# Expert rounds of a two-layer encoder: token rows by indirect DMA through a DRAM scratch instead of PE's gather and scatter

### What does this kernel compute?

```python
def moe_swiglu(h, router, w_gate, w_up, w_down):
    b, s, d = h.shape
    t = h.reshape(b * s, d)
    logits = (t @ router).astype(jnp.float32)
    top_val, top_idx = lax.top_k(logits, TOP_K)
    top_w = jax.nn.softmax(top_val, axis=-1)
    gates = jnp.sum(jax.nn.one_hot(top_idx, N_EXPERTS, dtype=jnp.float32) * top_w[..., None], axis=1)
    out = jnp.zeros((b * s, d), jnp.float32)
    for e in range(N_EXPERTS):
        out = out + gates[:, e:e + 1] * swiglu(t, w_gate[e], w_up[e], w_down[e]).astype(jnp.float32)
    return out.astype(h.dtype).reshape(b, s, d)
```

### What does the change do?

Two scratch tensors in DRAM are new. The normalised activations are stored in h_rows once. In each round two small matmuls and a few operations of DVE turn the one-hot matrix into a list of row numbers, one for each partition; an indirect DMA of the POOL queue fetches these 128 rows of 4 KB into xrow, and PE turns them with eight transposes. The round's result is copied to ysb by ACT and stored by an indirect DMA into y_rows, whose row is the token's number, plus 256 for its second expert; free slots go to spare rows. Four transfers fill y_rows with zeros before. The last round keeps the old way back (one scatter of eight matmuls). During the last round y_rows is read back, and DVE adds it to x with the two gates. h_hi, h_lo, gate_of and each round's y_hi, y_lo and place are gone. The row lists are made in the middle of a round for the next one (ROWS_AT = 3). The core of the diff:

```diff
+        h_rows = nc.dram_tensor("h_rows", (SEQ, D), F32, kind="Internal").ap()
+        y_rows = nc.dram_tensor("y_rows", (2 * SEQ + P, D), F32, kind="Internal").ap()
...
+            sp.wait_ge(y_saved, last_round * 16 + 16)
+            for c in range(TC):
+                sp.dma_start(yin[c][:, :, :], y_rows[0:2 * SEQ, :].rearrange("(r c p) d -> p c r d", r=2, p=P)[:, c]).then_inc(y_in[c], 16)
...
+            for c in range(TC):
+                pool.wait_ge(hg_ready, c + 1)
+                pool.dma_start(h_rows[c * P:(c + 1) * P, :], xn[:, c, :]).then_inc(h_saved, 16)
+            pool.memset(ysb[:, :], 0.0).then_inc(ysb_ready, 2)
...
+            def fetch_rows(rnd, first=False):
+
+                pool.wait_ge(rows_ready, rnd + 1)
+                if not first:
+                    pool.wait_ge(turned_ready, rnd * 2)
+                    pool.wait_ge(ticked, rnd * 2)
+                    pool.tensor_tensor(tick[:, :], C("ones")[:, 0:1], C("ones")[:, 0:1], ALU.mult).then_inc(ticked, 1)
+                pool.indirect_dma_start(xrow[:, :], None, h_rows, bass.IndirectOffsetOnAxis(ap=xrow_at[:, 0:1], axis=0)).then_inc(gathered, 16)
+
+            def save_rows(done):
+
+                pool.wait_ge(ysb_ready, done * 2 + 2)
+                pool.wait_ge(ticked, done * 2 + 1)
+                pool.tensor_tensor(tick[:, :], C("ones")[:, 0:1], C("ones")[:, 0:1], ALU.mult).then_inc(ticked, 1)
+                pool.indirect_dma_start(y_rows, bass.IndirectOffsetOnAxis(ap=yrow_now[:, 0:1], axis=0), ysb[:, :], None).then_inc(y_saved, 16)
+
+            pool.wait_ge(h_saved, 32)
+            fetch_rows(0, True)
+            pool.wait_ge(ysb_ready, 2)
+            for c in range(4):
+                pool.dma_start(y_rows[c * P:(c + 1) * P, :], ysb[:, :]).then_inc(y_zeroed, 16)
...
+            last_round = pool.value_load(info[0:1, 0:1], min_val=NE - 1, max_val=ROUNDS - 1)
+            with pool.Fori(0, last_round) as rnd:
+                save_rows(rnd)
+                fetch_rows(rnd + 1)
+            save_rows(last_round)
...
-            def gather(rnd):
-
-                pe.wait_ge(pick_ready, rnd * 4 + 4)
...
-                pe.wait_ge(place_ready, rnd + 1)
+            def slot_rows(rnd):
+
+                pe.wait_ge(pick_ready, rnd * 3 + 3)
+                for c in range(TC):
+                    last = mm(B[7][:, 0:2], pickr[:, c, :], sel[:, c, :], start=(c == 0), stop=(c == TC - 1))
+                last.then_inc(rows_made, 1)
+
+            def turn_rows(rnd):
+
+                pe.wait_ge(gathered, rnd * 16 + 16)
+                for b in range(2):
+                    for k in range(4 * b, 4 * b + 4):
+                        last = tr(B[4 + b][:, (k % 4) * P:(k % 4 + 1) * P], xrow[:, k * P:(k + 1) * P], ident)
+                    last.then_inc(turned_ready, 1)
+
+            def scatter():
+
+                pe.wait_ge(y_ready, 2)
+                pe.wait_ge(place_ready, 1)
                 for c in range(TC):
                     for half in range(2):
                         mm(B[4 + 2 * c + half][:, :], place[:, c, :], y_hi[:, half * 512:(half + 1) * 512], start=True, stop=False)
                         mm(B[4 + 2 * c + half][:, :], place[:, c, :], y_lo[:, half * 512:(half + 1) * 512], start=False, stop=True).then_inc(scattered, 1)
 
-            pe.wait_ge(h_hi_ready, 2)
-            pe.wait_ge(h_lo_ready, 2)
-            gather(0)
+            slot_rows(0)
+            turn_rows(0)
             pe.wait_ge(route_ready, 1)
...
@@ -864,24 +920,28 @@
                     n += 2
                     if j:
                         transpose_hidden(j - 1)
-                    else:
-                        scatter(rnd)
                     project(B[3 + 2 * (j % 2)], n)
                     n += 2
-                    if j == 0:
-
-                        pe.wait_ge(added, rnd * 4 + 4)
+                    if j == 1 and final:
+                        pe.wait_ge(place_pick, 2)
                         for c in range(TC):
                             last = tr(B[7][:, c * P:(c + 1) * P], pick[:, c, :], ident)
                         last.then_inc(placeT_done, 1)
-                    else:
+                    if j == ROWS_AT and not final:
+                        slot_rows(rnd + 1)
+                    if j:
                         if j == JB - 1:
-                            gather(rnd + 1)
+                            if not final:
+                                turn_rows(rnd + 1)
                             transpose_hidden(j)
                         project_down(j - 1, n)
                         n += 2
                 project_down(JB - 1, n)
-            scatter(rounds)
+
+            with pe.Fori(0, last_round) as rnd:
+                expert(rnd, False)
+            expert(last_round, True)
+            scatter()
...
                     if n == U_EXP + 1:
                         act.wait_ge(multiplied, (rnd + 1) * U_EXP + U_DENSE)
-                        result_out()
+                        act.wait_ge(y_saved, rnd * 16 + 16)
+                        for half in range(2):
+                            A(ysb[:, half * 512:(half + 1) * 512], B[half][:, :], ACT.Copy).then_inc(ysb_ready, 1)
...
+            with act.Fori(0, last_round) as rnd:
+                expert(rnd, False)
+            expert(last_round, True)
+            act.wait_ge(multiplied, last_round * U_EXP + U_DENSE + U_EXP)
+            for half in range(2):
+                A(y_hi[:, half * 512:(half + 1) * 512], B[half][:, :], ACT.Copy).then_inc(y_hi_ready, 1)
...
             def picks(rnd):
 
                 for c in range(TC):
-                    col = slot_of[:, bass.ds(rnd, 1), c]
-                    V.tensor_scalar(pick[:, c, :], C("slot"), col, None, ALU.is_equal).then_inc(pick_ready, 1)
-                    V.tensor_scalar(pickr[:, c, :], C("slot"), col, None, ALU.is_equal).then_inc(pick_ready, 1)
+                    V.tensor_scalar(pickr[:, c, :], C("slot"), slot_of[:, bass.ds(rnd, 1), c], None, ALU.is_equal).then_inc(pick_ready, 1)
+                V.tensor_scalar(sel[:, :, 1:2], row_of[:, bass.ds(rnd, 1), :].rearrange("p r c -> p c r"), 1.0, None, ALU.add).then_inc(pick_ready, 1)
+
+            def rows_out(rnd, first_time=False):
+
+                dve.wait_ge(rows_made, rnd + 1)
+                V.tensor_copy(xrow_at[:, :], B[7][:, 0:1])
+                V.tensor_scalar(unpicked[:, :], B[7][:, 1:2], 0.5, C("spare_row"), ALU.is_lt, ALU.mult).then_inc(row_steps, 1)
+                if not first_time:
+                    dve.wait_ge(y_saved, rnd * 16)
+                V.tensor_copy(yrow_now[:, :], yrow_next[:, :]).then_inc(row_steps, 1)
+                dve.wait_ge(row_steps, rnd * 2 + 2)
+                V.scalar_tensor_tensor(yrow_next[:, :], unpicked[:, :], -1.0, B[7][:, 1:2], ALU.add, ALU.add).then_inc(rows_ready, 1)
...
+            chain(V.scalar_tensor_tensor(row_of[:, 0:NE, :].rearrange("p r c -> p c r"), second[:, :, :], float(SEQ),
+                                         C("tok").unsqueeze(2).broadcast_to([P, TC, NE]), ALU.mult, ALU.add))
             dve.wait_ge(slots_ready, 1)
             picks(0)
+            rows_out(0, True)
...
-                    if n == UP_END(JB - 1):
-                        dve.wait_ge(placeT_done, rnd + 1)
+                    if n == SPLIT and final:
+                        for c in range(TC):
+                            V.tensor_scalar(pick[:, c, :], C("slot"), slot_of[:, bass.ds(rnd, 1), c], None, ALU.is_equal).then_inc(place_pick, 1)
+                        chain(V.tensor_scalar(gate_end[:, :].unsqueeze(1), row_of[:, bass.ds(rnd, 1), :], SEQ - 0.5, None, ALU.is_gt))
+                        chain(V.tensor_tensor(gate_end[:, :], gate_end[:, :], gate_step[:, :], ALU.mult))
+                        chain(V.tensor_tensor(gate_end[:, :], gate_end[:, :], w1[:, :], ALU.add))
+                    if n == UP_END(ROWS_AT - 1) and not final:
                         dve.wait_ge(later_ready, 1)
                         picks(rnd + 1)
-            add_back(rounds)
+                    if n == UP_END(ROWS_AT) + 3 and not final:
+                        rows_out(rnd + 1)
+
+            with dve.Fori(0, last_round) as rnd:
+                expert(rnd, False)
+            expert(last_round, True)
+            for c in range(TC):
+                dve.wait_ge(y_in[c], 16)
+                for which, w in enumerate((w1, w2)):
+                    for half in range(2):
+                        cols = slice(half * 512, (half + 1) * 512)
+                        if which:
+                            dve.wait_ge(y_mixed, 4 * c + half + 1)
+                        V.scalar_tensor_tensor(x[:, c, cols], yin[c][:, which, cols], w[:, c:c + 1], x[:, c, cols], ALU.mult, ALU.add).then_inc(y_mixed, 1)
```

(129 more changed lines are left out.)

### Where does the old version spend its time?

How to read it: one execution, slowest core, us unless ns; L and a number is a source line. 1 busy time by engine, 2 the same in 40 slices (tenths; PEclk the granted TensorE clock), 3 DMA queues, 4 the chain that set the end, 5 groups by cost and what they waited for, 6 DMA issues and landing times.

```text
span 1436.2 us, 19114 instructions
## 1 busy us (share of the span) xinstructions
PE 1383.8 (96%) x7084; PEld 1180.7 (82%) x7084; DVE 1131.1 (79%) x865; ACT 927.8 (65%) x816; POOL 67.2 (5%) x63
## 2 busy tenths in 40 slices
PE   7989999989969999999999999999999999999996
PEld 7679899969868888888888888888888888888885
DVE  5744645467577888888989888898988889889888
ACT  6444343454555777777777677777767767777776
POOL 0210200010136000000000000000000000000000
PEclk9989999999979999999999999999999999999999
DMA  9325665544166999999999899999989999998990
GB/s 359 96 89 162 231 198 179 180 143 147 48 231 235 376 378 328 362 375 335 355 376 376 314 375 375 336 356 366 375 321 365 365 349 358 375 376 315 375 364 33
DMA packets 191173, 418.33 MB, mean 291 GB/s; under 512 B 6561, under 2 KB 38817, under 8 KB 191009
## 3 DMA queue, kind: packets, MB, share of 16 engines
q1 hardware_dynamic: 191136, 417.84, 80.6%
HBM read 416.77 MB, written 1.05 MB: 291 GB/s over the span
## 4 chain that ended last, share of the span: by engine, by line
PE 91%; DVE 4%; ACT 3%; issue 1%; POOL 1%; DMA 0%; SPq 0%; DVEq 0%; ACTq 0%; POOLq 0%
PE bank L568 28%; PE bank L570 28%; PE bank L569 28%; PE bank L801 2%; PE bank L856 2%; DVE dw_lo L1133 1%; PE bank L649 1%; ACT dw_hi L914 1%; DVE xn L1159 1%; PE bank L813 1%; PE bank L814 1%; POOL win L482 1%; DMA raw<-in_ev_w_in 0%; ACT xn L926 0%; ACT hT_hi L946 0%
## 5 line engine op out<-in xcount | busy, mean ns | idle before, releaser
L1433 DVE TENSOR_TENSOR wlo<-raw,whi 128x2048 fp32r<-128x2048 f32 x288 | 658.6, 2292 | 98.7 <-ACT whi L1087 98.5
L1087 ACT ACTIVATE whi<-raw 128x2048 fp32r<-128x2048 f32 x288 | 553.1, 1923 | 168.9 <-PE bank L570 168.9
L568 PE MATMUL bank<-whi,xe_hi 128*128 128x512 f32 x896 | 354.5, 396 | 0.0
L570 PE MATMUL bank<-whi,xe_lo 128*128 128x512 f32 x896 | 349.8, 390 | 0.0
L569 PE MATMUL bank<-wlo,xe_hi 128*128 128x512 f32 x896 | 349.3, 390 | 0.0
L1133 DVE TENSOR_TENSOR dw_lo<-raw,dw_hi 128x2048 fp32r<-128x2048 f32 (+1 forms) x53 | 125.4, 2367 | 111.0 <-ACT dw_hi L914 110.9
L570 PEld LDWEIGHTS bank<-whi,xe_lo 128*128 128x128 f32 x896 | 168.4, 188 | 35.7
L569 PEld LDWEIGHTS bank<-wlo,xe_hi 128*128 128x128 f32 x896 | 168.7, 188 | 33.6
L568 PEld LDWEIGHTS bank<-whi,xe_hi 128*128 128x128 f32 x896 | 168.6, 188 | 33.2
L568 PE MATMUL bank<-whi,ht_hi 128*128 128x512 f32 x448 | 175.1, 391 | 0.0
L570 PE MATMUL bank<-whi,ht_lo 128*128 128x512 f32 x448 | 174.4, 389 | 0.0
(11 more groups left out here) (235 smaller groups left out, 1429.9 us busy)
## 6 DMA issues: line engine op xcount, KB each, us to landing
raw<-in_od_moe_w_up SPq DMA_DIRECT2D x104, 1024.0 KB, 5.5
raw<-in_od_moe_w_down SPq DMA_DIRECT2D x96, 1024.0 KB, 5.1
raw<-in_od_moe_w_gate SPq DMA_DIRECT2D x88, 1024.0 KB, 5.8
raw_more<-in_od_moe_w_gate SPq DMA_DIRECT2D x24, 1024.0 KB, 5.4
raw_more<-in_od_moe_w_down SPq DMA_DIRECT2D x16, 1024.0 KB, 5.0
raw<-in_ev_ffn_w_gate SPq DMA_DIRECT2D x11, 1024.0 KB, 5.4
raw<-in_ev_ffn_w_up SPq DMA_DIRECT2D x11, 1024.0 KB, 5.4
raw<-in_ev_ffn_w_down SPq DMA_DIRECT2D x11, 1024.0 KB, 4.8
```

Source lines behind the costliest of these rows:

```text
L568: mm(out, a[0], b[0], start=first, stop=False)
L570: return mm(out, a[1], b[0], start=False, stop=last)
L1087: A(whi[:, n % SPLIT, :], raw_of(U_DENSE + n), ACT.Copy).then_inc(hi_ready, 1)
L1433: V.tensor_tensor(wlo[:, n % SPLIT, :], raw_of(U_DENSE + n), whi[:, n % SPLIT, :].bitcast(F32), ALU.subtract).then_inc(lo_ready, 1)
```

### How fast was the old version?

| what | value |
|---|---|
| device time, median of 3 runs (lowest to highest) | 1435.77 us (1435.6 to 1437.18) |
| span of the profiled execution | 1436.2 us |
| PE busy over the span | 1383.8 us, 96% |
| DVE busy | 1131.1 us, 79% |
| ACT busy | 927.8 us, 65% |
| POOL busy | 67.2 us, 5% |
| read from HBM | 416.77 MB, 291 GB/s over the span |
| chain that ended last, by engine | PE 91%, DVE 4%, ACT 3% |
| first gather: first matmul starts, last xe_lo starts | 427.95 us, 435.67 us |
| ACT's whi waited for PE, 700 to 1300 us | 114.3 us in 163 waits |
| weight queue waited for DVE's wlo, 700 to 1300 us | 479.3 us in 205 waits |

### What did the forecast say?

The prediction took PE to bound the expert rounds, with the DMA engines close behind. From 1435.8 us it took 28 us for the rounds and added 3 us for the opening: 1411 us, 8 in 10 between 1399 and 1426.

### What happened to the run time?

The kernel now needs 1.3% less time.

| what | before | after |
|---|---|---|
| device time, median of 4 runs (lowest to highest) | 1436.47 us (1435.6 to 1438.67) | 1418.75 us (1417.03 to 1420.23) |
| ratio, 95% interval | | 0.9873 (0.986 to 0.9887) |
| span of the profiled execution | 1436.2 us | 1416.9 us |
| PE busy | 1383.8 us, 96% | 1346.1 us, 95% |
| POOL busy | 67.2 us, 5% | 108.2 us, 8% |

The kernel is 17.7 us faster. From that instruction on 16.0 us were gained.

The account below looks back on a forecast made before the run.

Parts of the forecast that it names:

- The rounds, forecast to give 28 us: All rounds: a middle of 28 us kept, between 16 plus some 4 us and all 38 us.
- PE sets the pace in the rounds; ACT, DVE and the weight queue follow.: Expert rounds of 123.2 us: PE always busy, ACT waits for PE, the weight queue for DVE to free a buffer.
- The feared way to slower: Rounds: indirect transfers land late or slow the weights, PE waits about 6 us each; 1441 us; slower given 0.09.
- 5.5 us of PE work leave a round, 0.9 us come, net 4.6 us.: Each round: gather, scatter and pick transposes go; eight transposes (0.8 us) and two tiny matmuls (0.1 us) come.
- The DMA engines come close behind, with a ceiling perhaps at 373 GB/s: Rounds: at 373 GB/s DMA needs 120.9 us against PE's 118.6; as a ceiling, only 2.3 us a round kept.
- the 38 us: Net PE gain over all rounds: 4.6 us in each of seven and 5.5 us in the last.
- The discount of 10 us: Rounds: 28 us expected instead of the full 38 us, because the DMA engines might limit the gain.
- The last round gains 5.5 us.: Last round: PE saves 5.5 us, against 4.6 us in each of the other seven.
- The opening loses 3 us.: Opening, before the first expert matmuls: PE waits about 10 us instead of 7 us of matmuls, 3 us lost.
- the 10 us for index matmul, index arithmetic, transfer and transposes: Opening: PE's expected wait for this chain, about 10 us, in place of 7 us of matmuls.
- The end hides the eight mixing operations.: End of the kernel: the eight mixing operations fit into DVE's idle time before the last matmuls.

### Why was the prediction right in direction and range, and 8 us too low?

The prediction was 1411 us (1399 to 1426), the measured time 1418.75 us. What decided the outcome: the change took about 5.5 us of matmuls out of each round, but the gather among them had been covering a wait. PE must turn the last hidden block (hid) of a round right after the up projection, and DVE, busy with weight splits, has it ready only 2.3 us later. With eight transposes in place of 32 matmuls PE stood idle for 1.34 us in each round but the last, and for 2.22 us in the last. With the transposes of that hidden block moved between two weight units, and nothing else changed, the round fell from 120.59 to 119.06 us and the kernel to 1406.3 us. So the wait took some 12 us of the gain. That the forecast's range held the measured time is in part luck: it took off 10 us for a limit of the DMA engines that was not there. The rounds, forecast to give 28 us, gave 19.1.

- **PE sets the pace in the rounds; ACT, DVE and the weight queue follow.** Right. The round went from 123.2 to 120.6 us because PE had less to do, and PE's matmuls never waited for a weight or a fetched row in the rounds. The feared way to slower, fetched rows that land so late that PE waits 6 us a round, did not come: in one round the fetch is issued at 863.07 us and PE turns the rows at 906.13, and a fetch lands 6.3 us after its issue. (Its price by the forecast's own terms was 1435.8 - 38 + 3 + 7 x 6 = 1443 us, not 1441.)
- **5.5 us of PE work leave a round, 0.9 us come, net 4.6 us.** Nearly right. Gather 3.52, scatter 1.81 and turned one-hot matrices 0.13 us went; the eight transposes came with 0.79 us from start to start, where no wait follows them, and the index matmuls with 0.14. The sum left out that the weight matmuls of a round then took 115.67 us in place of 115.22; the first ones behind the added transposes come more slowly (0.32 us in place of 0.23). With the wait out of the way 123.2 - 119.07 = 4.13 us a round were left.
- **The DMA engines come close behind, with a ceiling perhaps at 373 GB/s, and eat a quarter of the 38 us.** This is the step that failed. The share of 1.00 at 373 GB/s was not the most that the engines can do. With all saved activations read once more in each round of the changed kernel (1.05 MB) the time of six rounds stayed (723.40 against 723.55 us), and with the wait removed as well the engines moved 388 GB/s over 714 us without PE waiting. The discount of 10 us was near the 12 us of the wait by luck: its reason did not exist, the loss sat in PE's wait for DVE. The Trainium skill, "DMA: Bandwidth & Descriptors", "Where 436 GB/s comes from", gives some 358 GB/s, a stack's 716 GB/s divided by two cores, as what binds between HBM and SBUF, and 435 GB/s for the fabric. By the first number the 44.04 MB of weights alone would need 123 us a round, an estimate; measured with one core running were 119.07 us with 46.15 MB, so the measurement decides, and only the second number is not contradicted.
- **What was missed: removed work can have been a cover.** Cutting the gather of the kernel before to two matmuls (most of a round's token matrix left out), which takes 3.3 us of PE work out of a round and adds nothing, gained 2.1 us in the whole kernel (1433.78 against 1435.9 us). PE was idle for 2.05 us in each round, and in every second one the granted clock fell behind it, to 0.59 over 4.2 us, which cost 1.6 us more. That the gather was mostly free could be read from the trace before: hid was ready at 916.1 us, while the gather ran from 913.79 to 917.31, so only its last 1.2 us cost time.
- **The last round gains 5.5 us.** Wrong, for the same reason. The stretch from the eighth gather, at the end of the seventh round, to the last expert matmul took 137.89 us before and 135.79 after, 2.1 us less; by the forecast's terms it should have been 8.0 (2.7 for that gather, 1.8 for the scatter, 3.5 for the gather at the end). With the transposes of the hidden block moved, the stretch took 130.26 us, 7.6 less than before. In the changed kernel, with no transposes of rows at the end, PE waited 2.22 us there for hid, and the clock fell behind it, to the 1.2 GHz level for most of the next 4 us:

```profile
1390.91 0.66 PE L912 MATMUL bank<-cst,hid 128*128 128x128 f32 x4 [2.22 <-DVE hid L1496]
1391.33 0.57 PE L623 MATMUL bank<-whi,ht_hi 128*128 128x512 f32 x1
1391.69 0.63 PE L624 MATMUL bank<-wlo,ht_hi 128*128 128x512 f32 x1
...
1391.00:1395.00 4.00, 4.00 (x13) 3.23 (x14) 2.66 (x2) 0.60 (x1) 0.00 (x0) 0.57 0.00 0
```

- **The opening loses 3 us.** Right in kind, too small: 4.9 us. From POOL's second product of xn to the first expert matmul the time went from 22.73 to 27.63 us. The term at fault is the 10 us for index matmul, index arithmetic, transfer and transposes: they took 14.0 (422.37 to 436.36 us), where the gather had taken 6.85. On the other side 2.2 us came back ahead of them, where DVE no longer splits the activations (2.35 us). The fetch alone, from the issue to the first transposes, takes 9.5 us:

```profile
424.36 2.76 POOL L556 DMA_INDIRECT xrow<-h_rows,xrow_at  x1 [6.39 <-DVE yrow_next L1457]
...
433.83 1.97 PE L861 MATMUL bank<-cst,xrow 128*128 128x128 f32 x8 [10.87 <-DMA xrow<-h_rows,xrow_at]
```

- **The end hides the eight mixing operations.** Right in effect: they run from 1400.12 to 1405.50 and so past the last expert matmul at 1403.71, but the last scatter starts no later behind that matmul for it (3.04 us against 3.28 before). The time from that matmul to the end of the program fell from 14.91 to 13.19 us, since DVE no longer has a spare weight split of 2.29 us between the last results.

From the same point in both profiles: 4.9 us lost in the opening, 1.4 gained in the rest of the first round, 15.65 in six rounds, 2.1 in the last, 1.7 at the end: 16.0 us. The order of DVE's work, hid ahead of the splits, was not tried as another cure for the wait, and what makes the clock fall behind one such wait and not behind the next was not looked into.

### What carries over to other kernels?

Before counting removed work as gain, look at what becomes ready while it runs: if the next instruction of that engine needs something that comes 2 us later, only the rest of the work is worth anything, and an idle stretch of 2 us can cost the clock as well. Put independent matmuls (here one weight unit) between a producer and the instruction that waits for it, and look for such places first in loops whose last step differs from the others. A DMA share of 1.00 stood here at 373 GB/s, and 388 GB/s were moved later: with the consumer never waiting the share says nothing of a ceiling; a run with added traffic does.

### What did the runs show of the hardware?

- Idle stretches of the same length do not always cost the clock. After 2.05 us of idle PE (the kernel before with its gathers cut to two matmuls) it was low in every second round and untouched in the others; in the changed kernel it stayed at 1.00 after 1.34 us in all seven rounds, and fell after 2.22 us in the last.
- An indirect fetch of 128 rows of 4 KB held POOL for 0.97 us (median) and landed 6.3 us after its issue in the rounds; the first one took 2.76 and 9.4 us.
- DVE's first comparison of the logits, 128x128 with two inputs in SBUF, took 4.39 us in the kernel before and 2.59 us after, its sisters 0.28 us. It ended with POOL's weight split in both:

```profile
417.95 5.27 POOL L498 TENSOR_TENSOR wlo<-raw,whi 128x2048 fp32r<-128x2048 f32 x1 [1.49 <-ACT whi L911]
418.97 4.39 DVE L1361 TENSOR_TENSOR gt<-lg 128x128 f32<-128x128 f32 x1
423.29 0.28 DVE L1362 TENSOR_TENSOR eq<-lg 128x128 f32<-128x128 f32 x1
```

The Trainium skill, "SBUF — State Buffer", "SBUF: two separate sides", says that a DVE operation with two SBUF inputs and a GpSimd operation that reads SBUF take one pair of ports in turn, each for its whole length. The trace agrees: POOL's split ends at 423.22 us and the comparison at 423.36, in the changed kernel at 417.96 and 418.11.
